# A hybrid mLSTM and attention layer on eight cores: first stage re-ordered, and gate products of the merge issued in attention's last head

## What was changed

- First stage: the constants of the gates are loaded ahead of the norm's weights. The first key projection is issued as two halves, each waiting for its own half of the weights. The second key projection moves up to right behind the first transposes, and the reciprocal root of block 2 ahead of those. The casts of four weight halves move earlier or to another engine. The value projection of chunk 0's second half gets a bank of its own (RB[1]) and is issued ahead of the evictions, whose order with the square of block 8 is changed.
- Main loop: transposes that go through bank SB1 are evicted by ScalarE. In the one-block tile num_post comes behind the tile's projections, products and transposes; gates_slot_c in a fresh tile is issued just ahead of O_proj; two evictions of the first wide tile go to VectorE.
- Attention and merge: the weights of the first merge slice are loaded and cast earlier in the last head, and from that head's 21st step one matmul of five gate groups (40 in all, 410 columns) is issued per step. Three groups are copied to a new buffer by VectorE, two stay in their banks; the merge's first slice doesn't form them again.

```diff
@@ -432,12 +432,12 @@
...
             pg.add("act", lambda e: e.dma_start(out=ap, in_=src), writes=[(buf.u, key)], dma=sem)
+        aload(cst0, cst0.ap, cst0_d[:, :], ALL, "c_cst0")
         aload(wpre_bc, wpre_bc.ap, vec["norm_mix_pre"].partition_broadcast(P), ALL, "c_wpre")
-        aload(cst0, cst0.ap, cst0_d[:, :], ALL, "c_cst0")
         pg.add("act", lambda e: e.activation(out=jk.ap[:, 0:1], in_=neghalf.ap, func=AF.Square), reads=[neghalf], writes=[jk])
...
         PIECES = [(ch, hf) for ch in (1, 2, 3, 0, 4, 5) for hf in range(2)]
-        CAST_ENG = ("act", "dve") * 6
+        CAST_ENG = ("act", "dve", "act", "act", "act", "dve") + ("act", "dve") * 3
         LOAD_AT = {b: j for j, b in enumerate((10, 12, 14, 16, 17, 19), 6)}
@@ -514,8 +514,11 @@
...
             pg.add("pe", f, reads=[xsb, ident_b], writes=[bank_u[tb_]])
-            pg.add("dve", lambda e: e.tensor_copy(out=dst, in_=pb.rearrange("p (a b) -> p a b", a=KC)),
-                   reads=[bank_u[tb_]], writes=[(buf.u, b)])
+            src = pb.rearrange("p (a b) -> p a b", a=KC)
+            if tb_ == SB1:
+                pg.add("act", lambda e: e.activation(out=dst, in_=src, func=AF.Copy), reads=[bank_u[tb_]], writes=[(buf.u, b)])
+                return
+            pg.add("dve", lambda e: e.tensor_copy(out=dst, in_=src), reads=[bank_u[tb_]], writes=[(buf.u, b)])
 
@@ -685,17 +688,30 @@
...
                 bk = nextbank()
-                mm_group(bank(bk), [(xv[:, kc, :], Wm.ap[:, kc, 512:1024]) for kc in range(KC)],
-                         bank_u[bk], [(buf.u, c)] + Wd_(1))
+                if c == 0:
+                    def half(hf):
+                        def f(e):
+                            ins = None
+                            for kc in range(4 * hf, 4 * hf + 4):
+                                ins = e.matmul(bank(bk), lhsT=xv[:, kc, :], rhs=Wm.ap[:, kc, 512:1024],
+                                               start=(kc == 0), stop=(kc == KC - 1))
+                            return ins
+                        pg.add("pe", f, reads=[(buf.u, c), (Wm.u, (1, hf))], writes=[bank_u[bk]])
+                    half(0)
+                    half(1)
+                else:
+                    mm_group(bank(bk), [(xv[:, kc, :], Wm.ap[:, kc, 512:1024]) for kc in range(KC)],
+                             bank_u[bk], [(buf.u, c)] + Wd_(1))
                 k_ = ksb(c)
...
 
-            def V_mm(c, hv):
+            def V_mm(c, hv, bk=None):
                 buf, xv = xnT(c * P, P)
-                bk = nextbank()
+                if bk is None:
+                    bk = nextbank()
                 mm_group(bank(bk), [(xv[:, kc, :], Wm.ap[:, kc, 1024 + hv * 512:1536 + hv * 512]) for kc in range(KC)],
@@ -720,7 +736,7 @@
...
                                  bank_u[bk], Wd_(qk) + [(tb.u, c + j) for j in range(nb_)])
-                        if nb_ == 1 and h % 2 == 0:
+                        if (nb_ == 1 and h % 2 == 0) or (c == NPRE + 1 and 4 * qk + h < 2):
                             sts(qkT.ap[:, qk, h, 0:w_], bank(bk)[:, 0:w_], (P ** -0.5) if qk == 0 else 1.0,
@@ -907,9 +923,11 @@
...
             K_proj(0)
+            A_rstd()
             A_T(1)
...
             A_sc(2)
+            K_proj(1)
             A_sq(3)
@@ -919,12 +937,11 @@
...
                 A_rstd()
-                if b < 7:
+                if 2 < b < 7:
                     K_proj(b - 1)
                 A_G(b - 1)
-                if b == 6:
-                    W_cast(2)
-            W_cast(3)
+                if b in (5, 6):
+                    W_cast(b - 3)
             A_G(7)
@@ -936,12 +953,13 @@
...
             gates_slot2(0, SB1)
+            vb2 = V_mm(0, 1, RB[1])
             V_ev(0, 0, vb0)
+            A_sq(8)
+            A_sc(8)
+            V_ev(0, 1, vb2)
             V_ev(1, 0, vb1)
             gates_slot3(0)
-            A_sq(8)
-            A_sc(8)
-            V_proj(0, 1)
             A_sq(9)
@@ -982,7 +1000,7 @@
...
                         gates_slot_c()
-                    if fresh or not own(cn):
+                    if (fresh and tile_of[cn][1] > 1) or not own(cn):
                         num_post(c)
@@ -1006,11 +1024,9 @@
...
                         QK_proj(cn)
-                    if own(c) and fresh and late is not None:
-                        gates_slot_c()
                     I_mm(cn)
                     k_trans(cn)
-                    if own(c) and not fresh:
+                    if own(c) and not (fresh and tile_of[cn][1] > 1):
                         num_post(c)
@@ -1042,6 +1058,8 @@
...
                     A_sc(tails[0] + 1)
+                if own(c) and fresh and late is not None:
+                    gates_slot_c()
                 if own(cn):
@@ -1315,6 +1333,9 @@
...
             wstg = cw("wstg", [4, KC, P], F32)
+            MT0, MTW = P - 2, 410
+            pre = cw("pre", [3, MTW], F32)
+            PRE = {(1, 2): 0, (1, 3): 1, (2, 2): 2}
 
@@ -1324,12 +1345,12 @@
...
 
-            def wd_cast(cc_):
+            def wd_cast(cc_, which=(0, 1, 2, 3), eng=None):
                 if cc_ >= KC:
...
                 wd_ = Wd[cc_ % 2]
-                for i_ in range(4):
-                    eng_ = "pool" if i_ % 2 == 0 else "dve"
+                for i_ in which:
+                    eng_ = eng or ("pool" if i_ % 2 == 0 else "dve")
                     if i_ == 0:
@@ -1338,6 +1359,32 @@
...
                            reads=[(wstg.u, i_)], writes=[(wd_.u, i_)])
+
+            def merge_src(i, dt):
+                t0 = MT0 + dt * MTW
+                buf = (haT, hbT, xnT_own, xnT_own)[i]
+                if i > 1:
+                    rd = [(buf.u, NPRE + j) for j in range(t0 // P, (t0 + MTW - 1) // P + 1)]
+                elif i == 0:
+                    rd = [haT]
+                else:
+                    rd = [(buf.u, (h, e0 if e0 else "E")) for h in range(8) for (e0, n0) in EXT_TILES
+                          if e0 * P < t0 + MTW and (e0 + n0) * P > t0]
+                return buf, t0, rd
+
+            fill = []
+            for dt_, i_, bk_ in ((1, 2, 2), (1, 3, 3), (2, 2, 2), (0, 3, 3), (0, 2, 2)):
+                for kc_ in range(KC):
+                    def fl(dt_=dt_, i_=i_, bk_=bk_, kc_=kc_):
+                        buf, t0, rd = merge_src(i_, dt_)
+                        pg.add("pe", lambda e: e.matmul(bank(bk_)[:, 0:MTW], lhsT=Wd[0].ap[:, i_, kc_, :],
+                                                        rhs=buf.ap[:, kc_, t0:t0 + MTW], start=(kc_ == 0), stop=(kc_ == KC - 1)),
+                               reads=[(Wd[0].u, i_)] + rd, writes=[bank_u[bk_]])
+                        if kc_ == KC - 1 and dt_:
+                            sl_ = PRE[(dt_, i_)]
+                            pg.add("dve", lambda e: e.tensor_copy(out=pre.ap[:, sl_, :], in_=bank(bk_)[:, 0:MTW]),
+                                   reads=[bank_u[bk_]], writes=[(pre.u, sl_)])
+                    fill.append(fl)
             qk(0)
@@ -1363,10 +1410,14 @@
...
                         e_pv(hl)
-                    if hl == 7 and nl == 8:
+                    if hl == 7 and nl == 1:
                         wd_load(0)
-                    if hl == 7 and nl == 40:
-                        wd_cast(0)
+                    if hl == 7 and nl == 14:
+                        wd_cast(0, (2, 3), "dve")
+                    if hl == 7 and nl == 30:
+                        wd_cast(0, (0, 1))
+                    if hl == 7 and nl >= 20 and fill:
+                        fill.pop(0)()
                     softm(n)
@@ -1379,7 +1430,7 @@
...
                    writes=[(mergedT.u, (kc, 0)) for kc in range(KC)])
-            MT0, MTW = P - 2, 410
+            assert not fill
             for cc in range(KC):
@@ -1387,25 +1438,24 @@
...
                     dstep += 1
-                    srcs = (haT, hbT, xnT_own, xnT_own)
+                    gate_in = {}
                     for i in range(4):
-                        src = srcs[i]
-                        if src is xnT_own:
-                            rd = [(src.u, NPRE + j) for j in range(t0 // P, (t0 + w_ - 1) // P + 1)]
-                        elif src is haT:
-                            rd = [haT]
-                        else:
-                            rd = [(src.u, (h, e0 if e0 else "E")) for h in range(8) for (e0, n0) in EXT_TILES
-                                  if e0 * P < t0 + w_ and (e0 + n0) * P > t0]
+                        src, _, rd = merge_src(i, dt)
+                        gate_in[i] = (bank(bs[i])[:, 0:w_], bank_u[bs[i]])
+                        if cc == 0 and (dt, i) in PRE:
+                            gate_in[i] = (pre.ap[:, PRE[(dt, i)], :], (pre.u, PRE[(dt, i)]))
+                            continue
+                        if cc == 0 and dt == 0 and i > 1:
+                            continue
                         mm_group(bank(bs[i])[:, 0:w_],
...
                                  bank_u[bs[i]], [(wd.u, i)] + rd)
```

(12 more changed lines are left out.)

## The computation

```python
def reference(x, ...):                         # x (4, 4096, 1024) float32, one layer
    h = rmsnorm(x, norm_mix_pre)
    proj = h @ w_in                            # mLSTM q,k,v,i,f,o | FoX q,k,v,f | merge gates g_a,g_b
    # branch A: mLSTM, 4 heads, chunkwise matrix memory with gates log_i, log_f
    log_i = softcap(i_m + b_ml_i); log_f = log_sigmoid(softcap(f_m + b_ml_f))
    h_a = rmsnorm(mlstm_chunkwise(q_m, k_m, v_m, log_i, log_f), ml_head_norm) * sigmoid(o_m)
    y_a = h_a @ w_branch_a
    # branch B: 8 heads, causal softmax(q k / sqrt(d) + F_t - F_s) v, F = cumsum(log_sigmoid(f_f + b_fox_f))
    y_b = forgetting_attention(q_f, k_f, v_f, log_fg) @ w_branch_b
    merged = sigmoid(g_a + b_gate_a) * y_a + sigmoid(g_b + b_gate_b) * y_b
    x = x + rmsnorm(merged @ w_out, norm_mix_post)
    # ConvFFN
    u = causal_dwconv(rmsnorm(x, norm_ffn_pre) @ w_up, conv_w, conv_b)
    a, g = split(u, 2)
    return x + rmsnorm((gelu(g) * a) @ w_down, norm_ffn_post)
```

## Baseline

| | us |
|---|---|
| median of 3 runs | 1704.55 (1704.47 to 1710.46) |
| profiled execution, its own time | 1704.59 |
| its span on the slowest core (core 5) | 1703.1 |
| spans of the 8 cores | 1689.8 to 1703.1 |
| TensorE matmuls busy | 1624.5 (95%) |
| ScalarE busy | 908.0 (53%) |
| VectorE busy | 828.0 (49%) |
| GpSimd busy | 431.7 (25%) |

### Its profile

The page is one execution under the profiler, slowest core; times in us unless marked ns, Lnnn a source line. Parts: engine busy times, 40 slices in busy tenths (PEclk is TensorE's granted clock), DMA queues, the critical chain, the costliest instruction groups (busy, mean ns, idle before and its releaser), DMA issues.

```text
span 1703.1 us, 36349 instructions; the slowest of 8 cores (1689.8 to 1703.1 us)
## 1 busy us (share of the span) xinstructions
PE 1624.5 (95%) x12448; PEld 932.5 (55%) x12448; DVE 828.0 (49%) x1609; ACT 908.0 (53%) x1711; POOL 431.7 (25%) x557
## 2 busy tenths in 40 slices
PE   5899998999999999999998999999999999999998
PEld 2454554556667676676775555554454444444443
DVE  4673564562433433334332222324787486584781
ACT  4665664662766766766679222223664264362561
POOL 1110110000211112112111323234833343343442
PEclk9999999999999999999999999999999999999999
DMA  9651001009346246244334613116582443442421
GB/s 296 203 162 38 32 26 32 20 26 131 48 54 67 36 57 85 36 57 55 55 47 88 152 50 100 50 50 193 157 289 106 96 171 104 144 149 75 156 92 50
DMA packets 102226, 163.22 MB, mean 96 GB/s; under 512 B 72864, under 2 KB 75168, under 8 KB 92832
## 3 DMA queue, kind: packets, MB, share of 16 engines
q1 hardware_dynamic: 78576, 134.50, 26.8%
q0 software_dynamic: 23040, 25.69, 12.4%
q10 hardware_dynamic: 432, 0.72, 0.2%
HBM read 160.63 MB, written 30.15 MB: 112 GB/s over the span
## 4 chain that ended last, share of the span: by engine, by line
PE 86%; ACT 4%; issue 4%; DVE 3%; DMA 1%; POOL 1%; ACTq 0%; DVEq 0%; SPq 0%; POOLq 0%
PE psum L381 53%; PE psum L1127 10%; PE psum L1681 9%; PE psum L1271 6%; PE psum L1604 5%; ACT arena L1251 2%; ACT arena L537 1%; DVE arena L529 1%; DMA arena<-x 1%; PE psum L514 1%; PE psum L841 1%; DVE arena L1637 1%; ACT arena L480 0%; PE psum L784 0%; DMA arena<-arena 0%
## 5 line engine op out<-in xcount | busy, mean ns | idle before, releaser
L381 PE MATMUL psum<-arena 128*128 128x512 bf16 (+3 forms) x6796 | 1125.7, 312 | 35.5 <-ACT arena L537 9.1
L381 PEld LDWEIGHTS psum<-arena 128*128 128x128 bf16 x6796 | 566.2, 99 | 458.2 <-issue 60.2
L1251 ACT ACTIVATE arena<-psum,arena 128x512 bf16<-128x512 f32 (+1 forms) x576 | 371.1, 651 | 153.5 <-PE psum L381 141.9
L1637 DVE SCALAR_TENSOR_TENSOR arena<-psum,arena 128x511 f32<-128x511 f32 x352 | 255.1, 747 | 50.3 <-POOL arena L1626 21.0
L1104 DVE CAST arena<-psum 128x512 bf16<-128x512 f32 (+3 forms) x164 | 104.2, 643 | 257.8 <-PE psum L1127 133.9
L1127 PE MATMUL psum<-arena 128*128 128x512 bf16 (+3 forms) x896 | 219.2, 348 | 3.7 <-DVE arena L1104 2.6
L1271 PE MATMUL psum<-arena 128*128 128x129 bf16 x2112 | 214.7, 221 | 5.5 <-issue 3.4
L1271 PEld LDWEIGHTS psum<-arena 128*128 128x128 bf16 x2112 | 155.6, 98 | 72.5 <-issue 5.0
L1681 PE MATMUL psum<-arena 128*128 128x512 bf16 x704 | 153.1, 379 | 0.3
L1620 ACT ACTIVATE arena<-psum,arena 128x512 f32<-128x512 f32 x176 | 135.6, 778 | 23.1 <-PE psum L381 21.2
L1256 POOL TENSOR_TENSOR arena<-arena 128x128 bf16<-128x128 bf16 x128 | 57.9, 459 | 341.1 <-ACT arena L1251 339.7
(11 more groups left out here) (118 smaller groups left out, 1211.3 us busy)
## 6 DMA issues: line engine op xcount, KB each, us to landing
arena<-wup_scr SPq DMA_DIRECT2D x44, 1024.0 KB, 5.9
arena<-x SPq DMA_DIRECT2D x33, 512.0 KB, 5.5
arena<-w_merge SPq DMA_DIRECT2D x32, 512.0 KB, 7.3
arena<-w_mem SPq DMA_DIRECT2D x12, 1024.0 KB, 9.8
wup_scr<-w_up POOLq DMA_DIRECT2D x11, 1024.0 KB, 14.3
arena<-x SPq DMA_DIRECT2D x8, 1024.0 KB, 8.7
out<-arena SPq DMA_DIRECT2D x15, 512.0 KB, 3.0
arena<-w_fox POOLq DMA_DIRECT2D x24, 256.0 KB, 5.1
```

What stands on the lines that cost most here:

```text
L381: ins = e.matmul(out_ap, lhsT=l, rhs=r, start=(i == 0), stop=(i == n - 1))
L1251: pg.add("act", lambda e: e.activation(out=pt.ap[:, c0:512], in_=bank(lgb)[:, 0:512 - c0], func=AF.Exp, scale=float(P) ** -0.5, bias=bias_ ...
L1637: pg.add("dve", lambda e, ups=ups, yb=yb, cidx=cidx, sh=sh, jw=jw, ag=ag, w_=w_: e.scalar_tensor_tensor(out=yb.ap[:, ag, sh:w_], in0=ups[: ...
```

## Forecast, written ahead of the run

TensorE was taken as busy for 95% of the span, with gains only where it still waits: 4 + 3 + 3.8 = 10.8 us off 1704.55 gives 1693.8, predicted as 1694 us, range 1688 to 1700.5.

## On the chip

The edit saved 0.5% of the run time.

The kernel after took 1695.99 us (median), the kernel before 1704.55 us. The ratio is 0.995, with a 95% interval of 0.9936 to 0.9965, which on 1704.55 us is a gain of 6.0 to 10.9 us, 8.5 us in the middle. The forecast was 1694 us. In some executions of every kernel the four cores of one die run longer at a lower granted clock; ratios are taken from the other executions, and rows and moments from cores that were not so disturbed.

What follows compares the result with a forecast made beforehand.

Steps and rivals of the forecast that it cites:

- 6.8 us idle, so 40 steps hold 3.8 us: Attention's last head: TensorE's idle time hides 3.8 us of the merge's gate matmuls (6.92 us for 39); the rest lengthens it.
- some 71 steps: Last head: the number of steps over which the 6.8 us idle between 880 and 935 us was spread.
- TensorE has no gap behind, about 2 us: First stage: the second key projection moves into the 2.97 us wait ahead of the transposes at 24.47, gaining about 2 us.
- The bank of its own for the value projection: First stage: a separate bank fills the 2.67 us wait ahead of the value projection at 48.60, gaining 2 us more.
- The gate work: Tiles with gate decode: reversing two orders removes waits of 2.82 and 1.14 us plus 1.7 us of low clock; 3 counted.

Runs made afterwards that it cites:

- the fill alone: The kernel before with only the attention and merge part of the change (40 gate matmuls in the last head): ratio 0.9961, a gain of 6.6 us.
- the first part: The kernel after without the attention and merge part, so only first stage and main loop changed against the kernel before: ratio 1.000 (0.9983 to 1.0018).

## Afterwards

### Why the total was right and its terms were not

The main cause of the gain: 40 gate matmuls of the merge were put into attention's last head, where ScalarE's exponentials set the step and TensorE had room for them. With this part alone the kernel took 0.9961 of the time before (6.6 us less); with the rest of the change alone 1.000. The prediction had 1694 us from 4 us in the first stage, 3 us at the tiles with gate work, and 3.8 us in the last head, 10.8 us in all. Measured in the traces were nothing, nothing (-0.8 and 0 us, not told from zero) and 6.4 us. That 1695.99 us came so near is in part luck: two terms were too high by 7 us, the third too low by 2.6 us, and some 2 us of the 8.5 that the metric gained stand in no stage of the traces.

- *The last head, "6.8 us idle, so 40 steps hold 3.8 us".* Mechanism right, size wrong: all 6.9 us of the gate matmuls were hidden. The head grew from 48.1 to 48.3 us, and with the fill alone not at all. The step that failed is that room was read from TensorE's idle time. The shown busy times overlap what follows: before, four value matmuls were shown as 0.39 us and followed by the next logits 0.37 us after their start, though in the kernel after the next logits start 0.23 us behind such a group. With 40 fills in it, the same window of 55 us had 51.59 us busy against 48.16 (on another core), 3.4 us more for 6.9 us of matmuls. The right count was ScalarE's: 11 exponentials in 7.48 us before and 7.49 us after, 0.68 us each. By the starts of the rows logits take TensorE 0.21 us, values 0.23 and a fill 0.17, together 0.61. So there was room of 0.24 us a step, 9.6 us in 40 steps (an estimate from these rows). The count of "some 71 steps" was also off: the window holds 77, of which 13 belong to the head before, where TensorE had no idle time; in the 64 of the last head the idle time alone would have given 4.3 us.
- *The first stage, "TensorE has no gap behind, about 2 us".* The second key projection did fill the wait of 2.97 us ahead of block 2's transposes, but a new one of 3.65 us came one block later. The prediction followed the moved projection on TensorE and not its eviction on ScalarE. That engine takes its instructions in program order, so the squares of the next two blocks waited for the eviction: 20.8 to 25.0 us for block 3. Issued ahead of it again, block 3's came at 20.3 us, and attention began some 4.2 us earlier than in the kernel after. So this one position cost about as much as the whole first stage was to bring.
- *The bank of its own for the value projection, 2 us.* The 2.67 us wait ahead of that projection is gone, but only about 1 us came of it (median). On two cores whose clock stayed up here in the kernel after, block 7's to block 8's transposes took 12.6 us, against 13.9 us on the four such cores before. Where the clock fell it was 14.4 us after and 15.3 to 15.4 before, and that was on six cores after (0.69 between 45 and 50 us on core 5) and on four before. Cores that went from the one kind to the other lost what the bank gave.
- *The gate work, 3 of 5.6 us "since the moved logarithm now runs close ahead of the matmul that reads it".* The risk was named and counted too low. Three waits of TensorE, of 2.82, 1.31 and 1.14 us, went, and one of 6.37 us came on all cores, because on ScalarE the logarithm stands behind the scaling of the state, and that waits 3.40 us for VectorE to merge the states. (The 1.14 us had stood behind the table load that follows the logarithm, and not behind the logarithm itself, as the prediction read it.) With the logarithm back in its old place, and the rest as changed, the stretch from the 21st to the 25th chunk's state update took 65.6 us, against 68.0. The rest of the 6.37 us turned into a wait of 2.2 us for the same merged states and other small ones.
- The Trainium skill, page "ScalarE: Activation LUTs", section "What ACT_TABLE_LOAD costs", puts a switch of table sets at about 1283 ns for the load and 1380 ns more for a drain. The trace of the kernel after has the load (1.28 us) and not the drain: the logarithm starts at 270.27, 0.02 us after the load that began at 268.97, and the next load 0.02 us after the logarithm. So one load makes up 1.28 us of the wait of 6.37 us, not 2.66.

With the squares ahead of the moved projection and the logarithm back, both at once, the kernel took 0.9924 of the time before, the change as it was 0.995; their intervals (0.991 to 0.9937, 0.9936 to 0.9965) touch only at the ends. That the two new waits ate the gain of the first part is shown in the traces, each by itself, and by this time for both together. Each alone was not told from the change by time. How much of the metric's 8.5 us beyond the 6.6 of the fill belongs to anything is open: it is within the two intervals. The other edits of the first part (the casts, the evictions moved to ScalarE or VectorE, the order of the constants) were not timed one by one. From block 8's transposes to the 21st chunk it took 181.0 us in the kernel after and 182.4 before (median; 181.1 to 184.2 on its cores), a gain that the prediction doesn't have and of which the cause stays open.

### What to carry to other kernels

When one engine's work is moved up, follow the eviction that comes with it: it takes a place in another engine's program order, and what stood there waits for the moved work. Read the room on TensorE from the period that another engine sets (here 0.68 us per exponential) less the distance from start to start of its own matmuls (0.44 us a step), not from its idle share: here 3.8 us were read from that, and 6.9 fitted. An instruction that is put "as late as it will do" stands behind everything that its engine has to wait for by then.

### What was not expected of the hardware

- The cores differ by attention's first seven heads (467.0 to 476.3 us in the kernel before) more than by the whole change. The second head took 66.8 us on core 0 of the kernel before and 70.9 us on core 5; after the change 66.8 us (core 4) to 72.8 us (core 2). On core 5 before, TensorE idled 6.2 us in four waits there and in later heads, put down to "issue", that is to nothing the profile shows; on core 0 it had none. Which cores these are changes from run to run. This may be why 4 us at attention's start, seen in the traces, were not seen in the time of the slowest core with three or four runs.
- The clock stayed up on core 2 in the filled last head (1.00 from 880 to 935 us), as it had been without the fill (1.00 on core 5), and fell by contrast behind waits of some microseconds: 0.77 between 265 and 280 us, in which TensorE idled 6.37 us at a stretch.
